# Prompt attention: the causal mask of the diagonal block added by VectorE in PSUM instead of by a product on TensorE

### What does this kernel compute?

```python
def block(args):
    i, qlb, qrb = args
    s = (jnp.einsum('bqhr,bkr->bhqk', qlb, c_kv)
         + jnp.einsum('bqhp,bkp->bhqk', qrb, k_r)).astype(jnp.float32)
    qpos = i * Q_BLOCK + jnp.arange(Q_BLOCK)
    s = jnp.where(kpos[None, :] <= qpos[:, None], s, -jnp.inf)
    p = jax.nn.softmax(s, axis=-1).astype(c_kv.dtype)
    return jnp.einsum('bhqk,bkr->bqhr', p, c_kv)
```

### What was edited?

The fourth product of each row, the mask times the identity, accumulated onto the diagonal block in PSUM, is gone, with the two fp32r copies that it read. Instead VectorE, once a row's scores are complete, adds the fp32 mask to the diagonal block in PSUM and waits for that before it takes the maximum. The two tiles' space stays unused, so every other tile keeps its place.

```diff
-        cmask, cmaskR = small.put("cmask", [P, P]), small.put("cmaskR", [P, P], F32R)
-        identR = small.put("identR", [P, P], F32R)
+        cmask = small.put("cmask", [P, P])
+        small.here += 2 * 4 * P
...
-        o_low = sem("o_low")
+        o_low, s_mask = sem("o_low"), sem("s_mask")
...
-                    pe.wait_ge(made_r, 3)
+                    pe.wait_ge(made_r, 1)
...
                     last = mm3(out[:, 0:n], qH[:, hh, q], qL[:, hh, q], kH[:, hh, c0:c0 + n],
-                               kL[:, hh, c0:c0 + n], True, c0 + n <= P * qt)
-
-                last = nc.tensor.matmul(out[:, n - P:n], identR[:, :], cmaskR[:, :], start=False, stop=True)
+                               kL[:, hh, c0:c0 + n], True, True)
                 last.then_inc(s_ready, 1)
...
-                    hi(cmaskR[:, :], cmask[:, :]).then_inc(made_r, 1)
-                    hi(identR[:, :], ident[:, :]).then_inc(made_r, 1)
...
             def maximum(u, qi):
                 r, qt = 4 * u + qi, 4 * (u % 2) + qi
                 at, s = 1024 * (r % 2), slice(r % 4, r % 4 + 1)
+                last = psf[:, at + P * qt:at + P * (qt + 1)]
                 dve.wait_ge(s_ready, r + 1)
+                nc.vector.tensor_tensor(last, last, cmask[:, :], ALU.add).then_inc(s_mask, 1)
+                dve.wait_ge(s_mask, r + 1)
                 nc.vector.tensor_reduce(nmx[:, s], psf[:, at:at + P * (qt + 1)], AX.X, ALU.max,
                                         negate=True).then_inc(s_nm, 1)
```

### Where does the old version spend its time?

How to read it: one execution, slowest core, us unless ns; L and a number is a source line. 1 busy time by engine, 2 the same in 40 slices (tenths; PEclk the granted TensorE clock), 3 DMA queues, 4 the chain that set the end, 5 groups by cost and what they waited for, 6 DMA issues and landing times.

```text
span 1331.9 us, 23740 instructions
## 1 busy us (share of the span) xinstructions
PE 1291.3 (97%) x9298; PEld 1208.7 (91%) x9298; DVE 835.2 (63%) x1258; ACT 514.1 (39%) x902; POOL 429.7 (32%) x279
## 2 busy tenths in 40 slices
PE   8999999999999999999999999999999999999997
PEld 7788988788787559999899999999999999999987
DVE  5883066677766438279934455344544479898976
ACT  6333225667565424024322222222222234444461
POOL 2632335443332126751244444444434400000000
PEclk9999999999999999999999999999999999999998
DMA  9311101000026535630221222212222299758503
GB/s 330 125 61 33 48 5 60 19 17 5 17 68 229 175 148 183 222 109 25 97 74 68 77 81 77 83 64 81 81 73 89 79 335 339 246 165 268 160 1 135
DMA packets 70345, 151.58 MB, mean 114 GB/s; under 512 B 9106, under 2 KB 16658, under 8 KB 69810
## 3 DMA queue, kind: packets, MB, share of 16 engines
q1 hardware_dynamic: 70258, 150.39, 33.3%
HBM read 127.80 MB, written 22.56 MB: 113 GB/s over the span
## 4 chain that ended last, share of the span: by engine, by line
PE 80%; DVE 9%; issue 5%; ACT 2%; DMA 2%; POOL 1%; SPq 0%; POOLq 0%; DVEq 0%; ACTq 0%
PE ps L1006 23%; PE ps L1007 23%; PE ps L1008 23%; PE ps L1232 2%; DMA araw<-in_w_dn 2%; PE ps L1290 1%; DVE x L2140 1%; PE ps L1244 1%; PE ps L1014 1%; PE ps L1352 1%; PE ps L1245 1%; POOL rt L805 1%; DVE nmx L2380 1%; ACT pTH L1620 1%; PE ps L1317 1%
## 5 line engine op out<-in xcount | busy, mean ns | idle before, releaser
L975 POOL TENSOR_TENSOR ws<-wraw,ws 128x1024 fp32r<-128x1024 f32 x50 | 125.3, 2506 | 214.5 <-ACT ws L1620 214.5
L1006 PE MATMUL ps<-bHL,aHL 128*128 128x272 f32 x616 | 178.3, 289 | 4.5 <-DVE bHL L2830 4.3
L1008 PE MATMUL ps<-bHL,aHL 128*128 128x272 f32 x616 | 177.3, 288 | 0.0
L1007 PE MATMUL ps<-bHL,aHL 128*128 128x272 f32 x616 | 177.1, 288 | 0.0
L2673 DVE TENSOR_TENSOR bufP<-bufP,ps 128x544 f32<-128x544 f32 x66 | 47.5, 720 | 134.0 <-PE ps L1008 131.7
L1620 ACT ACTIVATE ws<-wraw 128x1024 fp32r<-128x1024 f32 x55 | 58.4, 1061 | 173.1 <-PE ps L1008 169.0
L1006 PEld LDWEIGHTS ps<-bHL,aHL 128*128 128x128 f32 x616 | 116.0, 188 | 5.6 <-DVE bHL L2830 5.5
L1007 PEld LDWEIGHTS ps<-bHL,aHL 128*128 128x128 f32 x616 | 116.1, 188 | 0.0
L1008 PEld LDWEIGHTS ps<-bHL,aHL 128*128 128x128 f32 x616 | 115.9, 188 | 0.0
L998 POOL TENSOR_TENSOR rt<-ms,mhalf 128x3 f32<-128x3 f32 (+1 forms) x3 | 3.0, 997 | 252.7 <-DVE ms L2860 252.7
L975 POOL TENSOR_TENSOR ws<-wsum,ws 128x1024 fp32r<-128x1024 f32 x20 | 57.7, 2887 | 60.5 <-ACT ws L1620 60.5
(11 more groups left out here) (375 smaller groups left out, 4478.4 us busy)
## 6 DMA issues: line engine op xcount, KB each, us to landing
araw<-in_w_dn SPq DMA_DIRECT2D x121, 256.0 KB, 3.2
wraw<-in_w_gu SPq DMA_DIRECT2D x44, 512.0 KB, 3.5
cp<-in_cache SPq DMA_DIRECT2D x64, 272.0 KB, 4.7
ab<-acts SPq DMA_DIRECT2D x34, 272.0 KB, 4.8
raw<-in_w_out SPq DMA_DIRECT2D x16, 512.0 KB, 4.4
acts<-bufC SPq DMA_DIRECT2D x22, 272.0 KB, 2.1
xt<-in_x_tok SPq DMA_DIRECT2D x9, 512.0 KB, 5.7
x<-x2s SPq DMA_DIRECT2D x8, 544.0 KB, 6.1
```

Source lines behind the costliest of these rows:

```text
L975: pool.tensor_tensor(w[:, 1, :], w_source(j), w[:, 0, :], ALU.subtract).then_inc(cw_lo, 1)
L1006: nc.tensor.matmul(out, wh, xh, start=start, stop=False)
L1007: nc.tensor.matmul(out, wh, xl, start=False, stop=False)
L1008: return nc.tensor.matmul(out, wl, xh, start=False, stop=stop)
```

### How long did it take before?

| | before |
|---|---|
| median of 3 runs | 1334.36 us (1334.12 to 1335.49) |
| the profiled execution: its own time | 1333.59 us |
| the profiled execution: span | 1331.9 us |
| TensorE busy | 1291.3 us (97%) |
| VectorE busy | 835.2 us (63%) |
| ScalarE busy | 514.1 us (39%) |
| GpSimd busy | 429.7 us (32%) |
| rows of prompt attention | 64, scored from 227 to 422 us |

### Faster or slower?

New time over old: 1.0114, so slower.

| | before | after |
|---|---|---|
| median | 1334.24 us (1332.71 to 1335.49, 4 runs) | 1349.29 us (1348.49 to 1352.53, 4 runs) |
| the profiled execution: its own time | 1333.59 us | 1348.87 us |
| the profiled execution: span | 1331.9 us | 1347.1 us |
| TensorE busy | 1291.3 us (97%) | 1292.9 us (96%) |
| VectorE busy | 835.2 us (63%) | 850.8 us (63%) |

The change makes the kernel slower: ratio 1.0114, 95% interval 1.0102 to 1.0126, 15 us by the medians. Not all of it is lost where the change acts. A landmark shows it: the first product of the output projection, which starts when the attention and the sample's part are done. The two lines are from the instructions of tile mH, of the kernel before and then of the kernel after: durations, then first and last start.

What follows compares the result with a forecast made beforehand. Prediction: TensorE is nearly the bound, but not alone, with VectorE working in order. 4.8 us lost less 1.6 us gained gave plus 3.2, taken as plus 2.5 as freed TensorE time may fill waits: 1337 us, range 1330 to 1343.

Steps and rivals of the forecast that it cites:

- Price of one addition: VectorE's 128x128 mask addition in PSUM: 0.29 us plus a 0.03 us wait, 0.32 us a row, 20 us in all.
- TensorE's freed time: Attention: each mask product takes 0.11 us of the chain of waits, so removing 64 frees at most about 7 us.
- The eight units with long rows beside them: Units where the next unit's 640 to 1024 key rows are weighed: about 0.6 us lost in each, 4.8 us.
- The other eight units: Attention units whose short rows leave more room: four come out even, four gain about 0.4 us, 1.6 us gained.
- The strongest rival: Attention: VectorE's idle quarter takes the additions, some 5 of 7 us return, 1329 us; faster by over 0.2% given 0.22.

Runs made afterwards that it cites:

- the addition off the path: The change with the mask left out; VectorE instead adds mask to mask into unused SBUF before waiting for each row's scores; 1359.28 us, ratio 1.0190.

### Why was the prediction wrong?

The prediction was 1337 us, 1330 to 1343, slower as the likeliest; the time is 1349.3 us. The direction was right and the size was not. The sum failed in two places: the term for the units with short rows, and the stages behind the attention, which it left out.

**The cause of the measured 15 us.** About 10 us are lost in the attention, because VectorE's order of work bounds it as much as TensorE's: the 64 additions cost 11.7 us there, and the 64 products that TensorE no longer does give back 1.6 us (with the mask left out altogether the attention took 201.39 us, before 202.95, with the change 213.11). It started 0.9 us earlier, so that 8.9 us were left at the output projection. About 6 us more are lost in the feed-forward stages, whose code is untouched, and this loss comes and goes with the length of TensorE's program, which the change made 128 instructions shorter. With 64 products put in at the attention's start, so that it was as long as before, the change lost nothing there (-1.0 us), and the kernel before, made longer by the same 128 instructions, lost 3.8 us. It is not the length alone: with the addition done twice, the program as short as with the change, 2.6 us were lost, and with 78 instructions more than before 0.1 us.

**Price of one addition.** Predicted 0.32 us with its wait, 20 us in all, from the nearest form. Measured 0.29 us, and 0.33 us from its start to the maximum's. Right.

**TensorE's freed time.** Predicted at most 7 us, from 0.11 us of the chain each. The row read was an exception: six of the seven mask products in that chain take 0.06 us, an estimate of 4.3 us for all. Measured 1.6 us, with the mask left out and nothing in its place. The sum gave 0.1 to 0.4 us back per unit of four rows, where that run shows 0.1 us (1.6 over 16).

**The eight units with long rows beside them.** Predicted 0.6 us lost in each, 4.8 us: three additions less the idle time ahead of the last low part, and the fourth in the way of the last row. Measured between 0.34 and 0.77 us in seven of them and 1.54 us in the first, where the granted clock was 0.81 and not 0.93; 5.9 us in all. The reading of one unit's timeline, with TensorE waiting for the last low part and for the scaling, was right.

**The other eight units.** Predicted: short rows leave VectorE room, four units come out even and four gain 0.4 us, 1.6 us gained. Measured: 0.52 to 0.59 us lost in every one of the seven that can be told apart, 3.9 us. This is the step that failed in the attention. It took idle time for room, and it gave TensorE's freed time a worth that it did not have: even with no addition at all none of these seven units gained more than 0.16 us. VectorE did have idle time of 0.57 and 0.32 us in such a unit, but as waits for ScalarE, and ScalarE was waiting for VectorE: the addition moved the whole loop, and both waits were unchanged behind it. Doing the addition twice shows it again: the second cost 16.5 us of its 21. And it is VectorE's time that costs, not that a row's maximum needs the addition's result: work on data that no row uses, put ahead of VectorE's wait for each row's scores, cost 0.54 of its busy time, the additions 0.56 of theirs.

**What the sum did not have at all.** It ended at the attention's end and took for granted that what comes behind would shift as a block. A kernel before that merely started its attention 8.7 us later did shift as a block, to 0.1 us. The change did not, and cost 6 us more behind it. The error of 12 us is so about half in the short rows' term and half in the stages that the sum left out.

**The strongest rival** (TensorE's order stays the bound nearly everywhere, 1329 us) fails by the same numbers: the attention paid for 0.56 of the added VectorE work, though VectorE was busy only 73% of the stretch read ahead of the prediction.

What stays open is why a shorter program delays a load. In four of the kernels a 512 KB weight load took about 1.4 us longer with a 16 KB instruction fetch 1.4 to 2.1 us after its issue; with the change TensorE then waited 2.1 us, and the granted clock was at its lower level for a part of the next microseconds. In the other four the load was not late: three had no fetch in it, and in one a fetch came 3.2 us after the issue, near its end. No run moved the fetch alone, and for the second place that was late it is not shown what came late. In the Trainium skill, "Runtime: NRT & Kernel Launch", section "Instruction fetch mechanics", instruction memory is refilled by DMA in blocks of 16 KiB, which are 256 instructions, and the cost of crossing a block is called mostly hidden. The traces agree on the block: with the change there are six packets of 16 KB in each 100 us behind the attention. The profile does not say which engine a fetch is for, but in a full stretch of 10 us there TensorE does 82 products and 82 weight loads, which uses up 256 instructions in about 16 us. TensorE had only three waits in the 60 us from 649 us, the one of 2.1 us among them, so most fetches cost nothing that shows.

### What carries over to other kernels?

Idle time on an engine is room only if what it waits for does not hang on that engine itself: follow each wait back once around, and where the loop returns, price added work at half its length or more, not at nothing: the additions cost 0.56 of theirs here, and a second helping 0.78. Where two engines alternate at this pace, moving 0.06 us of work from the one to the other at 0.33 us is a loss, whichever is called the bound. A change in the number of one engine's instructions can move time in stages that it does not touch: compare a landmark behind the change with the end, and if they disagree, put the instruction count back with neutral work before explaining the difference. Take a landmark ahead of the change as well: here the start had moved by 0.9 us between two executions of the same work.

### What did the runs show of the hardware?

- The time of the last stages moved with the length of TensorE's program ahead of them: of 9,298 weight loads and as many products, 128 instructions fewer cost 2.6 to 6.3 us of 1334 in four kernels, 128 more cost 3.8 us and 78 more 0.1 us, without any change in the work there.
- A wait of TensorE can cost twice. A wait of 2.1 us at 669 us was followed by a granted clock of 0.77 and 0.89 in two stretches of 5 us, and the place cost 2.7 us; a wait of 1.0 us at the same place in the kernel before was followed by none, with the clock at 1.00.
- The granted clock differs between executions in stages with the same work. In the ten microseconds behind the attention's last scaling it was 0.66 in five of the kernels, 0.83 with no mask, 0.55 with the addition off the path and 0.50 in the kernel before with 128 instructions more, and the part for the sample took 1.6 us less, 1.3 us more and 1.6 us more than before in these three.
- A 128x256 addition with both operands in SBUF has a median of 415 ns and a maximum of 2369 ns, and the 128x128 one with an operand in PSUM is 283 to 300 ns in all 64. The view of tile idle in the kernel with the addition off the path, its timeline on VectorE, and GpSimd's at the same time:

```profile
L2377 DVE TENSOR_TENSOR idle<-cmask x64: 399/415/2369, 227.5 to 440.9; 128x256 f32<-128x256 f32 x64
```
```profile
320.67 1.24 DVE L2377 TENSOR_TENSOR idle<-cmask 128x256 f32<-128x256 f32 x1
```
```profile
320.37 1.26 POOL L915 TENSOR_TENSOR prob<-prob,rsm 128x640 f32<-128x640 f32 x1 [5.81 <-DVE rsm L2365]
```

The addition lasted 1.24 us and ended at 321.91 us, 0.28 us after GpSimd's scaling. The Trainium skill, "SBUF — State Buffer", section "Who interferes with whom", has it that a VectorE instruction with two SBUF inputs contends with a GpSimd instruction that reads SBUF, and one with at most one SBUF input does not, outside the modes that use both ports; the traces agree on both, the PSUM form never taking more than 300 ns.
